# Head norms inside the last differential step, layer 2's residual for tokens only, and tables of root and exponential loaded early

## The chip, the cores and the metric

The kernel runs on one core of a Trainium2 chip. The metric is the device time of one execution in microseconds (us). Engines are named as the profile names them: PE is TensorE, DVE is VectorE, ACT is ScalarE, POOL is GpSimd, and SP issues the DMAs.

## What is computed

Two blocks run one after the other over 512 tokens of width 1024, in fp32. The first is a two-layer block (Fourier and convolution heads, then a pooling mixer, a gated feed-forward after each). The second has two layers with an attention and a squared-relu MLP each, over the tokens and, in its first layer, over 256 context rows too. The change lies mostly in its second layer, whose attention is differential:

```python
def diff_weights(qblk, keys):
    s = jnp.einsum('bqhtd,bkhtd->bhtqk', qblk, keys).astype(jnp.float32) * scale
    p = jax.nn.softmax(s, axis=-1)
    return p[:, :, 0] - lam * p[:, :, 1]
...
def head_out(o):
    o32 = o.astype(jnp.float32)
    o32 = o32 * lax.rsqrt(jnp.mean(jnp.square(o32), axis=-1, keepdims=True) + SUBLN_EPS)
    o32 = o32 * subln_g * (1.0 - lam_init)
    return o32.astype(o.dtype).reshape(B, n, H * 2 * d) @ wo
...
for i in range(DEPTH):
    need_ctx = i < DEPTH - 1
    ...
    x = layer_norm(alpha * x + g1 * ax, ln1_g[i], ln1_b[i])
    fx = sqrelu_mlp(x * (1.0 + sc2) + sh2, mlp_w1[i], mlp_w2[i])
    x = layer_norm(alpha * x + g2 * fx, ln2_g[i], ln2_b[i])
    if need_ctx:
        ctx = layer_norm(alpha * ctx + cg1 * ac, ln1_g[i], ln1_b[i])
        ...
```

There are 8 heads (H) of two key halves of 64 (d), and 768 keys: 512 tokens and 256 context rows. `head_out` takes one root per token and head, over the 128 numbers of the head.

## The kernel before

**Products.** A product of fp32 matrices is three fp32r matmuls (high by high, low by high, high by low; `product`, L605). The weights come in blocks of 128x2048. SP streams them into a ring of three slots (`raw`), POOL splits every half block into its high part (L476) and its low part (L478) in the order of the program (`split_run`), and PE takes a block when both halves are split. A slot is loaded again when PE is done with it.

**Order.** Each engine's instructions stand in the order in which they are written; engines meet at semaphores (`when(name, n)` waits for the n-th signal of a name). There is no scheduler: what stands ahead on an engine is done first, waits included.

**Stages.** First block with norms n1 to n5, attention A with its out-projection, norm l1, MLP 0, norm l2, differential attention B, its out-projection `woB`, norm l3, MLP 1, norm l4, the store. A norm squares X on ACT (`norm_squares`, L1194), sums over partitions on PE (L638), takes the root on ACT (L1198), and DVE makes the scaled rows. `layernorm` also leaves a residual to POOL (`norm_residual`): eight multiplications by the kept scale (L582, signal `l2_y`) and eight of scale and shift (L585). In l2 both run over 768 columns, tokens and context. The kept scale is in `rstd`, and `rstd_r`, the buffer of one of the four key halves `kB`, lies in the same place; so ACT's `key_hi(1)` waits for the last `l2_y`.

**Attention B.** Four steps of two heads each (`diff_step`; PE has three in a loop and the last unrolled, ACT and DVE all four in a loop). A step makes keys, queries and values, then ten rounds u. In rounds 0 to 7 PE makes a unit's scores (L1138) beside the products of the step's values (L1115); DVE takes the maxima (L2108), ACT the exponentials (L1554), DVE the difference of the two halves (`finish`: L2084, L2092), PE turns it two rounds later (`diff_turn`, L1069), ACT copies the turned piece (`aT`), and PE multiplies it with the values (`diff_values`, L1077): head 0 of the step at u = 7, head 1 behind round 9. DVE's `take_values` (L1915) copies the result into `O`.

**Head norms.** They stand behind the last step, for the eight heads in one piece: DVE scales and clamps (L2121, L2125), ACT squares (L1568), PE sums with 64 matmuls of one column (L1163), DVE and ACT make the root and its inverse on a piece of 128x32 (`hnorm`, L2128 to L2138, with the flag for small heads), PE spreads each factor over 128 columns (L1171), DVE multiplies (L2142), ACT and DVE split the head into high and low parts, and PE starts `woB` with `dense`.

**Tables.** ACT's root and exponential need different tables. The compiler puts an ACT_TABLE_LOAD ahead of the first instruction that needs another table than the one loaded.

Of the kernel before, what the change touches and what calls it, by code (L numbers as in the profile page):

```python
# [22 lines left out]
ALU = mybir.AluOpType  # L23
# [58 lines left out]
TURNED_B = [[], [], [0], [1], [2], [3], [], [4], [5], [6, 7]]  # L82

# [78 lines left out]
def build(nc, ins, out):  # L162
    ctx = ExitStack()
    with ctx:
# [23 lines left out]
        for late, early in (("oB_small", "cd"), ("oB_t", "cy"), ("oB_sq", "csq"), ("oB_ms", "cmu"), ("oB_n", "crstd"),  # L188
                            ("oB_b", "cvar")):
            shared[late] = (early, 4)  # L190
        share("y", {n: KT for n in norms if n not in ("n3", "n5")})
# [169 lines left out]
        kB = [[k012[:, 0, :], k012[:, 1, :]], [k012[:, 2, :], rstd_r[:, :]]]  # L361
        ps = ctx.enter_context(nc.psum_tensor("ps", [P, 8, 512], F32))
# [6 lines left out]
        def window(n):  # L369

            return (max(0, n - 1), min(QT, n + 2)) if n < QT else (0, 0)

# [97 lines left out]
        def _(pool):  # L470
# [106 lines left out]
            def norm_residual(name, use, cols):  # L577

                width = sum(n for _, n in cols)
                pool.wait_ge(*when(f"{name}_kept", 1))  # L580
                for i in range(KT):
                    pool.tensor_tensor(X[:, i, 0:width], X[:, i, 0:width], rstd[:, 0:width], ALU.mult).then_inc(sem(f"{name}_y"), 1)  # L582
# [9 lines left out]
            norm_residual("l2", 2, X_CTX)  # L592
            split_run(ring_end(B_QKV + 2), ring_end(B_ML1 + 2))
# [5 lines left out]
        def _(pe):  # L599
# [507 lines left out]
            def diff_step(st, last):  # L1107
# [42 lines left out]
                if not last:  # L1150
                    query_product(st + 1, 1)
                diff_values(1, 8 * st + 7, 2 * st + 1)

# [6 lines left out]
            for h in range(8):  # L1160
                pe.wait_ge(*when("oB_sq", h + 1))
                for t in range(QT):
                    mm = pe.matmul(ps[:, 4, h * QT + t:h * QT + t + 1], tmp[:, h % 4, t * P:(t + 1) * P], ones[:, 0:1],  # L1163
                                   start=True, stop=True)
                mm.then_inc(sem("oB_ms"), 1)
            pe.wait_ge(*when("oB_r", 2))
            for h in range(8):
                if h >= 4:
                    pe.wait_ge(*when("oB_n", h - 3))
                for t in range(QT):  # L1170
                    mm = pe.matmul(ps[:, 4 + h % 4, t * P:(t + 1) * P],  # L1171
                                   hnorm[:, 1, h * QT + t:h * QT + t + 1].to_broadcast([P, P]), ident[:, :], start=True, stop=True)
                mm.then_inc(sem("oB_b"), 1)
            dense("woB", B_WOB, X_ONLY, "OB_split")
# [6 lines left out]
        def _(act):  # L1181
# [3 lines left out]
            def norm_squares(name, src, ready, before, each, width):  # L1185

                for k in range(KT):
# [192 lines left out]

            act.wait_ge(*when("tables", 16 * 4))
# [113 lines left out]
            with act.Fori(0, 4) as st:  # L1495
# [15 lines left out]
                def key_hi(m):  # L1511
# [5 lines left out]
                    if m == 1:  # L1517
                        act.wait_ge(*when("l2_y", KT))
# [27 lines left out]
                for u in range(10):  # L1546
                    if u < 8:

                        act.wait_ge(*when("turnB", 8 * st + u + (2 if u < 2 else 1)))
                        for t in range(2):  # L1550
# [4 lines left out]
                                           accum_out=c[:, 2 + t:3 + t]).then_inc(sem("sB_free"), 1)  # L1555
                    if u in V_COPIES:
                        take_heads_values(V_COPIES[u])

                    for v_u in TURNED_B[u]:
# [6 lines left out]
            for h in range(8):  # L1566
                act.wait_ge(*when("oB_t", h + 1))
                act.activation(tmp[:, h % 4, 0:T], tmp[:, h % 4, 0:T], ACT.Square).then_inc(sem("oB_sq"), 1)  # L1568
            act.wait_ge(*when("oB_flag", 1))
            act.activation(hnorm[:, 1, :], hnorm[:, 1, :], ACT.Sqrt, scale=1.0 / P, bias=epsr[:, 2:3]).then_inc(sem("oB_std"), 1)  # L1570
            for h in range(8):
                act.wait_ge(*when("oB_n", h + 1))
                copy(Ahi[:, h, 0:T], O[:, h, 0:T]).then_inc(sem("OB_hi"), 1)
            layernorm("l3", X_ONLY, 3)
# [5 lines left out]
        def _(dve):  # L1580
# [39 lines left out]
            def layernorm(name, cols, use):  # L1620
# [9 lines left out]
                if use is not None:  # L1630
                    for nth, part in enumerate(PASSES[name]):
                        for k in range(KT + 2):
# [3 lines left out]
                            if k >= 2:  # L1636
                                split_lo_modulated(name, nth, k - 2, use, cols)
                    dve.tensor_copy(rstd[:, 0:width], norm_scale(name, 0, width)).then_inc(sem(f"{name}_kept"), 1)
# [26 lines left out]

            s = v("sink", 0, 16)
# [377 lines left out]
            with dve.Fori(0, 4) as st:  # L2044
# [56 lines left out]
                for u in range(9):  # L2101
# [10 lines left out]
                    if u == 7:  # L2112
                        take_values(0)
                take_values(1)

            dve.wait_ge(*when("oB", 9))
            for i in range(9):
                if i < 8:
                    if i >= 4:
                        dve.wait_ge(*when("oB_ms", i - 3))  # L2120
                    dve.tensor_scalar(tmp[:, i % 4, 0:T], O[:, i, 0:T], SUB_SCALE, SUB_CLAMP, ALU.mult, ALU.min).then_inc(sem("oB_small"), 1)  # L2121
                if i >= 1:
                    h = i - 1
                    dve.wait_ge(*when("oB_small", h + 1))
                    dve.tensor_scalar(tmp[:, h % 4, 0:T], tmp[:, h % 4, 0:T], -SUB_CLAMP, None, ALU.max).then_inc(sem("oB_t"), 1)  # L2125

            dve.wait_ge(*when("oB_ms", 8))
            dve.tensor_tensor(hnorm[:, 1, :], ps[:, 4, 0:8 * QT], over0[:, :], ALU.mult).then_inc(sem("oB_own"), 1)  # L2128
            dve.wait_ge(*when("oB_own", 1))
            dve.tensor_tensor(hnorm[:, 1, :], hnorm[:, 1, :], over0[:, :], ALU.mult).then_inc(sem("oB_own"), 1)  # L2130
            dve.wait_ge(*when("oB_own", 2))
            dve.tensor_scalar(hnorm[:, 0, :], hnorm[:, 1, :], SUB_OVER, None, ALU.is_lt).then_inc(sem("oB_flag"), 1)
            dve.wait_ge(*when("oB_std", 1))
            dve.tensor_tensor(hnorm[:, 0, :], hnorm[:, 0, :], over0[:, :], ALU.mult).then_inc(sem("oB_own"), 1)
            dve.reciprocal(hnorm[:, 1, :], hnorm[:, 1, :]).then_inc(sem("oB_r"), 1)
            dve.wait_ge(*when("oB_r", 1))
            dve.wait_ge(*when("oB_own", 3))
            dve.tensor_tensor(hnorm[:, 1, :], hnorm[:, 1, :], hnorm[:, 0, :], ALU.mult).then_inc(sem("oB_r"), 1)  # L2138
            for i in range(9):
                if i < 8:  # L2140
                    dve.wait_ge(*when("oB_b", i + 1))
                    dve.scalar_tensor_tensor(out=O[:, i, 0:T], in0=O[:, i, 0:T], scalar=lamt[:, 6:7], in1=ps[:, 4 + i % 4, :],  # L2142
                                             op0=ALU.mult, op1=ALU.mult).then_inc(sem("oB_n"), 1)
                if i >= 1:
                    split_lo("OB_split", "OB_hi", i - 1, O[:, i - 1, 0:T], T)
# [123 lines left out]
```

## Time and profile before

| what | value |
|---|---|
| median of 3 runs | 2805.6 us (2800.45 to 2809.15) |
| the profiled execution | 2805.51 us |
| its span | 2803.5 us |
| PE busy | 2641.2 us, 94% |
| DVE, ACT, POOL busy | 1274.7 (45%), 651.8 (23%), 1326.3 us (47%) |
| mean granted clock of PE | 0.971 of 2.4 GHz |

The span is counted from the first to the last instruction. A granted clock of 1.00 is 2.4 GHz and 0.50 is 1.2 GHz. In a timeline each line is a run of like instructions: start and length in us, engine, line, operation, what it writes and reads, how many. In brackets stands the time for which the engine was idle before it, and what released it. A matmul of fp32 numbers counts as two. In this profile attention B's step 0 starts at about 2050, step 3 at about 2285, and woB at 2361.

### The profile page before, as it was taken

Reading aid. Unit: us, or ns where it says so; the run is one execution under the profiler, and the core shown is the slowest. Engines: PE = TensorE matmul, PEld = TensorE weight load, DVE = VectorE, ACT = ScalarE, POOL = GpSimd, SP = SyncE. Lnnn points to the kernel's source line nnn. Section 1 sums busy time; section 2 is a strip of 40 time slices with the busy share of each in tenths; the row PEclk is TensorE's granted clock in tenths of the full one; section 3 lists DMA queues with packets and bytes.
Section 4 is the critical chain, followed back from the end, with each engine's and each line's share of the span. In section 5 each row is a group of like instructions: output and inputs, shape, how many; then the busy total and the mean of one; then the engine's idle time right before and its main releaser. Section 6 shows DMA issues by size and latency. Waiting matters only on the chain.

```text
span 2803.5 us, 38699 instructions
## 1 busy us (share of the span) xinstructions
PE 2641.2 (94%) x14444; PEld 2125.2 (76%) x14444; DVE 1274.7 (45%) x1897; ACT 651.8 (23%) x1223; POOL 1326.3 (47%) x862
## 2 busy tenths in 40 slices
PE   7989999999999989889989999999889998899997
PEld 6667777777777768656868888888678887678886
DVE  6941222253222235454354444444676663455455
ACT  2220000031000023577131000000255552211112
POOL 6356555535555553133545333333262221676661
PEclk9999999999999999999999999999899998999998
DMA  5124444434444431000111111111111100222221
GB/s 188 49 79 155 150 144 148 145 102 154 139 146 146 146 128 61 31 1 2 50 41 57 61 61 61 60 60 60 34 43 45 44 31 23 86 95 93 94 97 53
DMA packets 67370, 235.59 MB, mean 84 GB/s; under 512 B 8144, under 2 KB 9552, under 8 KB 67152
## 3 DMA queue, kind: packets, MB, share of 16 engines
q1 hardware_dynamic: 65792, 233.64, 25.2%
q8 instruction: 64, 1.05, 0.2%
q10 hardware_dynamic: 1488, 0.69, 0.1%
q14 instruction: 26, 0.21, 0.0%
HBM read 232.21 MB, written 2.10 MB: 84 GB/s over the span
## 4 chain that ended last, share of the span: by engine, by line
PE 82%; DVE 9%; issue 4%; POOL 2%; ACT 2%; DMA 1%; DVEq 0%; SPq 0%; ACTq 0%; POOLq 0%
PE ps L605 64%; PE ps L1138 2%; PE ps L798 2%; PE ps L1077 2%; PE ps L760 2%; PE ps L1115 2%; PE ps L1003 1%; PE ps L989 1%; POOL X L582 1%; DVE X L2015 1%; PE ps L724 1%; DVE Alo L1615 1%; DMA raw<-in_stream 1%; DVE tmp L1608 1%; PE ps L1069 1%
## 5 line engine op out<-in xcount | busy, mean ns | idle before, releaser
L476 POOL TENSOR_SCALAR whi<-raw 128x1024 fp32r<-128x1024 f32 x332 | 361.3, 1088 | 1165.0 <-DMA raw<-in_stream 1164.7
L478 POOL TENSOR_TENSOR wlo<-raw,whi 128x1024 fp32r<-128x1024 f32 x332 | 807.7, 2433 | 27.7
L605 PE MATMUL ps<-Ahi,whi 128*128 128x512 f32 (+1 forms) x2128 | 730.8, 375 | 37.1 <-DVE Alo L1615 17.7
L605 PE MATMUL ps<-Alo,whi 128*128 128x512 f32 (+1 forms) x2128 | 720.3, 370 | 0.0
L605 PE MATMUL ps<-Ahi,wlo 128*128 128x512 f32 (+1 forms) x2128 | 718.4, 369 | 0.0
L605 PEld LDWEIGHTS ps<-Ahi,whi 128*128 128x128 f32 x2128 | 375.8, 190 | 127.6 <-issue 21.5
L605 PEld LDWEIGHTS ps<-Alo,whi 128*128 128x128 f32 x2128 | 377.1, 191 | 66.6 <-issue 0.7
L605 PEld LDWEIGHTS ps<-Ahi,wlo 128*128 128x128 f32 x2128 | 375.0, 190 | 69.2
L605 PE MATMUL ps<-hhi,whi 128*128 128x512 f32 x1120 | 373.7, 370 | 20.5 <-DVE X L2015 19.3
L605 PE MATMUL ps<-hhi,wlo 128*128 128x512 f32 x1120 | 373.5, 370 | 0.0
L605 PE MATMUL ps<-hlo,whi 128*128 128x512 f32 x1120 | 370.7, 368 | 0.0
L2015 DVE SCALAR_TENSOR_TENSOR X<-ps,modT,X 128x512 f32<-128x512 f32 (+1 forms) x384 | 237.2, 654 | 91.1 <-PE ps L605 89.8
L2001 DVE TENSOR_TENSOR tmp<-tmp 128x768 f32<-128x768 f32 (+1 forms) x64 | 83.0, 1300 | 388.2 <-ACT tmp L1477 369.1
L1778 DVE TENSOR_TENSOR tmp<-ps,tmp 128x512 f32<-128x512 f32 x44 | 28.7, 687 | 488.9 <-PE ps L605 488.9
L605 PEld LDWEIGHTS ps<-hhi,whi 128*128 128x128 f32 x1120 | 192.5, 188 | 66.4 <-DVE X L2015 25.7
L605 PEld LDWEIGHTS ps<-hlo,whi 128*128 128x128 f32 x1120 | 192.3, 188 | 39.4
L605 PEld LDWEIGHTS ps<-hhi,wlo 128*128 128x128 f32 x1120 | 192.4, 188 | 38.5
L1477 ACT ACTIVATE tmp<-ps 128x512 f32<-128x512 f32 x96 | 47.1, 525 | 675.3 <-PE ps L605 673.0
L1183 ACT ACTIVATE arena<-ps 128x256 f32<-128x256 f32 (+5 forms) x196 | 102.6, 542 | 314.4 <-PE ps L798 157.3
L1791 DVE TENSOR_TENSOR X<-ps,X 128x512 f32<-128x512 f32 x176 | 121.6, 691 | 98.8 <-PE ps L605 95.2
L1183 ACT ACTIVATE hhi<-tmp 128x512 fp32r<-128x512 f32 (+1 forms) x108 | 74.7, 698 | 311.4 <-DVE tmp L1778 226.1
L575 POOL TENSOR_SCALAR tmp<-tmp,sm 128x256 f32<-128x256 f32 (+2 forms) x96 | 63.0, 658 | 148.7 <-DVE sm L1970 148.6
(276 smaller groups left out, 2787.1 us busy)
## 6 DMA issues: line engine op xcount, KB each, us to landing
raw<-in_stream SPq DMA_DIRECT2D x428, 512.0 KB, 3.8
X<-in_xT SPq DMA_DIRECT2D x2, 1024.0 KB, 6.4
arena<-in_dft SPq DMA_DIRECT2D x1, 2048.0 KB, 16.7
out_xT<-X SPq DMA_DIRECT2D x2, 1024.0 KB, 4.3
X<-in_ctxT SPq DMA_DIRECT2D x1, 1024.0 KB, 19.1
w<-in_stream SPq DMA_DIRECT2D x2, 512.0 KB, 4.2
vec<-in_vec SPq DMA_DIRECT2D x1, 364.5 KB, 7.5
arena<-in_fmap SPq DMA_DIRECT2D x1, 256.0 KB, 12.2
```

Source lines behind the costliest of these rows:

```text
L476: pool.tensor_scalar(whi[:, s, part], raw[:, s, part], 1.0, 1.0, ALU.mult, ALU.mult).then_inc(sem("w_hi"), 1)
L478: pool.tensor_tensor(wlo[:, s, part], raw[:, s, part], whi[:, s, part], ALU.subtract).then_inc(sem("w_split"), 1)
L575: pool.tensor_scalar(prob, prob, sm[:, u % 8, 2:3], 1.0, ALU.mult, ALU.mult).then_inc(sem("pA"), 1)
L605: mm = pe.matmul(dst[c], w[:, b % RING, off:off + P], rhs(k, part, c0, n), start=(k == 0 and w is whi and part == 0), stop=(k == kn - 1 an ...
L760: mm = pe.matmul(ps[:, WOUT_BANK[j], :], w[:, at:at + P], a[:, k, 0:T], start=(k == 0 and w is hi and a is Ahi), stop=(k == KT - 1 and w i ...
L798: mm = pe.matmul(ps[ADA_GROUP * g:ADA_GROUP * (g + 1), 6 + e, 0:256], csil[:, k, first:first + ADA_GROUP], raw[:, at % RING, k * 256:(k + ...
L1077: mm = pe.matmul(ps[:, 6, :], vB[:, t, hh * P:(hh + 1) * P], aT[:, t, :], start=(t == 0), stop=(t == NTT - 1))
L1115: mm = pe.matmul(ps[:, 6 + t % 2, 0:256], a[:, k, t * P:(t + 1) * P], w[:, (B_QKV + 2) % RING, k * 256:(k + 1) * 256], start=(k == 0 and a ...
L1183: return act.activation(dst, src, ACT.Copy, scale=scale)
L1791: dve.tensor_tensor(X[:, m, 0:T], ps[:, 4 + m % 2, :], X[:, m, 0:T], ALU.add).then_inc(sem(f"{name}_dfree"), 1)
L2001: dve.tensor_tensor(tmp[:, j, 0:width], r, r, ALU.mult).then_inc(sem(f"{name}_mul"), 1)
L2015: mm = dve.scalar_tensor_tensor(out=X[:, m, c0:c0 + n], in0=ps[:, 4 + len(cols) * (m % (4 // len(cols))) + c, 0:n], scalar=mod(l, 5, m, c) ...
```

## The change

1. **l2's residual for tokens only.** DVE copies 512 columns of the scale into X's context columns, which nothing reads any more (`kept_l2`), after the modulated rows are made, and not into `rstd`. POOL multiplies 512 columns instead of 768. ACT's `key_hi(1)` has no wait for `l2_y`.
2. **Head norms inside the last step.** POOL scales, clamps and squares heads 0 to 5 (`EARLY`): heads 0 to 3 between the splits of the last two blocks of step 3's weights, heads 4 and 5 behind them and behind step 3's fourth unit of scores; only then come the splits of woB. PE sums the six heads with 24 matmuls of 32x128 at u = 7, turns the sums at u = 8, waits for the factors (`oB_r`) and spreads heads 0 to 2 ahead of the second values, heads 3 to 5 behind them. ACT and DVE have the last step unrolled too. DVE takes the first values at u = 8, behind `finish(7)`, then makes the six heads' factors and norms heads 0 to 2, then takes the second values. woB's first two blocks go k by k, with the sums, the turn and the spreading of heads 6 and 7 behind k = 1, 2 and 4; its last two blocks as before.
3. **Tables.** ACT loads the root's table at the start of every norm's squares, the exponential's at the start of attention A, and the root's at u = 8 of the last step.
4. DVE fills the columns of ones that the new sums use, at the start of the program.

The core of the diff, POOL first, then PE, ACT and DVE:

```diff
-            norm_residual("l2", 2, X_CTX)
-            split_run(ring_end(B_QKV + 2), ring_end(B_ML1 + 2))
+            norm_residual("l2", 2, X_ONLY)
+            split_run(ring_end(B_QKV + 2), B_QKV + 11)
+            for h in range(EARLY):
+                pool.wait_ge(*when("oB", h + 2))
...
+                if h == 4:
+                    pool.wait_ge(*when("sB", 16 * 3 + 8))
+                head = O[:, h, 0:T].rearrange("p (a n) -> p a n", a=2)
+                pool.tensor_scalar(square(h), head, SUB_SCALE, SUB_CLAMP, ALU.mult, ALU.min).then_inc(sem("oB_early"), 1)
...
+                pool.tensor_scalar(square(h), square(h), -SUB_CLAMP, None, ALU.max).then_inc(sem("oB_early"), 1)
...
+                pool.tensor_tensor(square(h), square(h), square(h), ALU.mult).then_inc(sem("oB_early"), 1)
+                if h == 3:
+                    split_run(B_QKV + 11, B_WOB)
+            split_run(B_WOB, ring_end(B_ML1 + 2))
...
-                if not last:
+                    if u == 7 and last:
+                        heads_sums(range(EARLY), 7)
+                    if u == 8 and last:
+                        heads_turned(range(EARLY), 7)
+                if last:
+                    pe.wait_ge(*when("oB_r", 2))
+                    for h in range(3):
+                        head_scale(h)
+                else:
                     query_product(st + 1, 1)
                 diff_values(1, 8 * st + 7, 2 * st + 1)
...
+            def heads_sums(heads, bank):
+                for h in heads:
+                    if h < EARLY:
+                        pe.wait_ge(*when("oB_early", 3 * h + 3))
+                    else:
+                        pe.wait_ge(*when("oB_sq", h - EARLY + 1))
+                    for t in range(QT):
+                        mm = pe.matmul(ps[32 * t:32 * t + 32, bank, 0:P], one_of(h), square(h)[:, t // 2, t % 2 * P:t % 2 * P + P],
+                                       start=(h == heads[0]), stop=(h == heads[-1]), skip_group_check=True)
...
-            dense("woB", B_WOB, X_ONLY, "OB_split")
+            pe.wait_ge(*when("oB_n", 3))
+            for h in range(3, EARLY):
+                head_scale(h)
+            for k in range(KT):
...
+                if k == 1:
+                    pe.wait_ge(*when("oB", 9))
+                    heads_sums(range(EARLY, 8), 6)
+                if k == 2:
+                    heads_turned(range(EARLY, 8), 6)
+                if k == 4:
...
+                    for h in range(EARLY, 8):
+                        head_scale(h)
...
             def norm_squares(name, src, ready, before, each, width):
+                act.preload_act_table(ACT.Sqrt)
...
-                    if m == 1:
-                        act.wait_ge(*when("l2_y", KT))
...
+                    if u == 8 and last:
+                        act.preload_act_table(ACT.Sqrt)
...
-                    if u == 7:
+                    if u == (8 if last else 7):
                         take_values(0)
+                if last:
+                    early_heads()
                 take_values(1)
...
+            def early_heads():
+                heads_inverse(True, ps[:, 7, P:P + EARLY * QT])
+                for h in range(3):
+                    head_normed(h)
+                head_small(0)
+                for h in range(2):
+                    head_lo(h)
```

POOL's order behind l2's residual, before; `whi` and `wlo` are the split weights, and from here to l3 only splits follow, in a loop:

```order
L582 TENSOR_TENSOR X<-X,rstd 128x768 x8
L585 TENSOR_SCALAR X<-X,rg,rb 128x768 x8
L494 UNCONDITIONAL_BRANCH
L494 ISA
L476 TENSOR_SCALAR whi<-raw 128x1024
L477 ISA
L478 TENSOR_TENSOR wlo<-raw,whi 128x1024
```

After, from head 3's square to the splits of woB's first block (`arena` holds the heads, X's context columns take the squares of heads 0 to 3):

```order
L631 TENSOR_SCALAR X<-arena 128x2x256
L633 TENSOR_SCALAR X<-X 128x2x256
L635 TENSOR_TENSOR X<-X 128x2x256
L501 TENSOR_SCALAR whi<-raw 128x1024
L503 TENSOR_TENSOR wlo<-raw,whi 128x1024
L501 TENSOR_SCALAR whi<-raw 128x1024
L503 TENSOR_TENSOR wlo<-raw,whi 128x1024
L631 TENSOR_SCALAR arena<-arena 128x512
L633 TENSOR_SCALAR arena<-arena 128x512
L635 TENSOR_TENSOR arena<-arena 128x512
L631 TENSOR_SCALAR arena<-arena 128x512
L633 TENSOR_SCALAR arena<-arena 128x512
```

The splits of step 3's last block stand between two pieces of squares, and woB's blocks, which before followed at once as their loads landed, come behind head 5's square.

PE's order in the tail, before, from the last unit's scores to the first products of woB:

```order
L1138 MATMUL ps<-k_71,q_72 128x384 x4
L1138 MATMUL ps<-rstd_r,q_72 128x384 x4
L1077 MATMUL ps<-arena 128x512 x6
L1069 MATMUL ps<-ident,std 128x128 x6
L1069 MATMUL ps<-ident,tmp 128x128 x12
L1077 MATMUL ps<-arena 128x512 x6
L1163 MATMUL ps<-ones,tmp 128x1 x32
L1171 MATMUL ps<-ident,hnorm 128x128 x32
```

After, the same stretch (L1122 are the values, L1114 the turns, L1215 the sums, L1223 their turn, L1229 the spreading of the factors):

```order
L1122 MATMUL ps<-arena 128x512 x6
L1114 MATMUL ps<-ident,std 128x128 x6
L1215 MATMUL ps<-X,vec 32x128 x16
L1215 MATMUL ps<-arena,vec 32x128 x8
L1114 MATMUL ps<-ident,tmp 128x128 x6
L1223 MATMUL ps<-ident,std 128x24
L1114 MATMUL ps<-ident,tmp 128x128 x6
L1229 MATMUL ps<-ident,hnorm 128x128 x12
L1122 MATMUL ps<-arena 128x512 x6
L1229 MATMUL ps<-ident,hnorm 128x128 x12
```

The sums and the factors moved ahead of the second values and between the turns; heads 6 and 7 are left for woB's first half.

## Rows read from the trace of the kernel before

**Rows 1.** The page, part 4: share of the chain that ended last, by engine.

```profile
PE 82%; DVE 9%; issue 4%; POOL 2%; ACT 2%; DMA 1%; DVEq 0%; SPq 0%; ACTq 0%; POOLq 0%
```

**Rows 2.** Timelines where the differential attention starts: start, us, engine, line, operation, count, [idle <-releaser].

```profile
2042.15 15.28 POOL L582 TENSOR_TENSOR X<-X,rstd 128x768 f32<-128x768 f32 x8
...
2052.33 0.70 DVE L1911 TENSOR_TENSOR ps<-ps,tmp 128x512 f32<-128x512 f32 x1
...
2057.52 0.80 ACT L1183 ACTIVATE k<-ps 64x768 fp32r<-64x768 f32 x1 [8.09 <-POOL X L582]
...
2061.23 2.92 PE L1138 MATMUL ps<-k,q 128*128 128x384 f32 x8 [8.25 <-DVE rstd_r L2065]
...
2135.30 0.81 ACT L1183 ACTIVATE k<-ps 64x768 fp32r<-64x768 f32 x1 [2.88 <-DVE ps L1911]
...
2428.82 11.82 POOL L582 TENSOR_TENSOR X<-X,rstd 128x512 f32<-128x512 f32 x8 [16.19 <-DVE rstd L1638]
```

**Rows 3.** Timelines of VectorE and GpSimd at the end of step 2.

```profile
2241.21 1.01 DVE L2092 SCALAR_TENSOR_TENSOR tmp<-tmp,sm 128x768 f32<-128x768 f32 x1
...
2246.84 3.26 DVE L2092 SCALAR_TENSOR_TENSOR tmp<-tmp,sm 128x768 f32<-128x768 f32 x1
...
2246.89 2.40 POOL L478 TENSOR_TENSOR wlo<-raw,whi 128x1024 fp32r<-128x1024 f32 x1
```

**Rows 4.** Timelines of TensorE, VectorE and GpSimd in step 3.

```profile
2287.84 1.66 PE L1138 MATMUL ps<-k,q 128*128 128x384 f32 x8 [0.83 <-DVE rstd_r L2065]
...
2299.82 1.82 DVE L2108 TENSOR_REDUCE sm<-ps 128x1 f32<-128x768 f32 x2 [0.16 <-PE ps L1138]
...
2303.32 1.82 DVE L2108 TENSOR_REDUCE sm<-ps 128x1 f32<-128x768 f32 x2 [0.18 <-PE ps L1138]
...
2316.69 1.04 POOL L476 TENSOR_SCALAR whi<-raw 128x1024 fp32r<-128x1024 f32 x1 [24.31 <-DMA raw<-in_stream]
```

**Rows 5.** TensorE's timeline in the tail; last, the chain of waits (start, us, what).

```profile
2314.32 5.31 PE L1077 MATMUL ps<-arena 128*128 128x512 f32 x12
...
2320.63 0.85 PE L1069 MATMUL ps<-ident,std 128*128 128x128 f32 x6 [0.99 <-ACT arena L1183]
...
2326.93 8.21 PE L1077 MATMUL ps<-arena 128*128 128x512 f32 x12 [0.90 <-ACT arena L1183]
...
2337.85 12.41 PE L1163 MATMUL ps<-ones,tmp 128*128 128x1 f32 x64 [2.71 <-ACT tmp L1568]
...
2352.05 9.51 PE L1171 MATMUL ps<-ident,hnorm 128*128 128x128 f32 x64 [1.80 <-DVE hnorm L2138]
...
2361.57 43.53 PE ps L605 x192
```

**Rows 6.** Windows (busy us of PE, PEld, DVE, ACT, POOL, PEclk, DMA, GB/s); VectorE's timeline.

```profile
2320.00:2325.00 5.00, 2.88 (x15) 2.30 (x16) 4.43 (x5) 2.11 (x3) 3.53 (x3) 0.74 0.00 0
...
2325.00:2330.00 5.00, 4.10 (x9) 2.13 (x8) 0.00 (x0) 0.81 (x1) 0.00 (x0) 0.50 0.00 0
...
2350.00:2355.00 5.00, 3.20 (x16) 3.12 (x16) 1.96 (x7) 0.37 (x2) 0.00 (x0) 0.50 0.00 0
...
2350.29 0.19 DVE L2128 TENSOR_TENSOR hnorm<-ps,over 128x32 f32<-128x32 f32 x1 [5.73 <-PE ps L1163]
```

**Rows 7.** Timelines of TensorE and ScalarE in n5, l1 and l3.

```profile
1032.07 1.99 PE L638 MATMUL ps<-tmp,ones 128*32 128x128 f32 x32 [0.15 <-ACT tmp L1194]
...
1033.59 1.28 ACT L1198 ACT_TABLE_LOAD   x1
...
1034.89 0.37 ACT L1198 ACTIVATE std<-ps,epsr 128x128 f32<-128x128 f32 x1
...
1421.12 1.28 ACT L1198 ACT_TABLE_LOAD   x1
...
2407.05 0.28 ACT L1183 ACTIVATE std<-ps 128x128 f32<-128x128 f32 x1 [42.20 <-PE ps L638]
...
2409.30 4.81 ACT L1194 ACTIVATE tmp<-X 128x512 f32<-128x512 f32 x8 [1.97 <-DVE X L1626]
```

More of the change, by code:

```diff
@@ L82 @@
 TURNED_B = [[], [], [0], [1], [2], [3], [], [4], [5], [6, 7]]
+EARLY = 6
+NORM_BANK = (7, 2, 3, 7, 4, 5, 6, 7)
 X_ONLY = [(0, T)]
@@ L1158, in _ @@
             diff_step(3, True)
[L1160 to L1173, printed above, removed]
@@ L1175, in _ @@
+            pe.wait_ge(*when("oB_n", 8))
+            for i in (2, 3):
+                columns("woB_done", [(SPLITS[B_WOB + i], B_WOB + i)], X_ONLY, [[ps[:, 2 * i + j, :]] for j in range(2)])
             layernorm("l3", X_ONLY, "woB_evac", 0)
@@ L1492, in _, with heads_row, diff_step @@
             layernorm("l2", X_CTX, 2)
-            with act.Fori(0, 4) as st:
+            def heads_row(nth):
+                act.wait_ge(*when("oB_ms", nth))
+                copy(std[:, 0:P], ps[:, 8 - nth, 0:P]).then_inc(sem("oB_row"), 1)
+            def diff_step(st, last):
                 b = 3 * st + B_QKV
@@ L1555, in _ @@
                                            accum_out=c[:, 2 + t:3 + t]).then_inc(sem("sB_free"), 1)
+                    if u == 8 and last:
+                        act.preload_act_table(ACT.Sqrt)
                     if u in V_COPIES:
                         take_heads_values(V_COPIES[u])
+                    if u == 9 and last:
+                        heads_row(1)
                     for v_u in TURNED_B[u]:
@@ L2041, in _, with diff_step @@
             layernorm("l2", X_CTX, 2)
-            with dve.Fori(0, 4) as st:
+            def diff_step(st, last):
                 def turned(r, bank, scale):
@@ L2134, in _, with heads_inverse @@
[L2134 to L2145, printed above, removed]
+            def heads_inverse(early, sums):
+                part = head_columns(early)
+                own, r, nth = (0, 0, 1) if early else (3, 2, 2)
+                flags, roots_h, over = hnorm[:, 0, part], hnorm[:, 1, part], over0[:, part]
+                dve.wait_ge(*when("oB_col", nth))
+                dve.tensor_tensor(roots_h, sums, over, ALU.mult).then_inc(sem("oB_own"), 1)
+                dve.wait_ge(*when("oB_own", own + 1))
+                dve.tensor_tensor(roots_h, roots_h, over, ALU.mult).then_inc(sem("oB_own"), 1)
+                dve.wait_ge(*when("oB_own", own + 2))
+                dve.tensor_scalar(flags, roots_h, SUB_OVER, None, ALU.is_lt).then_inc(sem("oB_flag"), 1)
+                dve.wait_ge(*when("oB_std", nth))
+                dve.tensor_tensor(flags, flags, over, ALU.mult).then_inc(sem("oB_own"), 1)
+                dve.reciprocal(roots_h, roots_h).then_inc(sem("oB_r"), 1)
+                dve.wait_ge(*when("oB_r", r + 1))
+                dve.wait_ge(*when("oB_own", own + 3))
+                dve.tensor_tensor(roots_h, roots_h, flags, ALU.mult).then_inc(sem("oB_r"), 1)
@@ new lines, in early_heads @@
+            def early_heads():
+                heads_inverse(True, ps[:, 7, P:P + EARLY * QT])
+                for h in range(3):
+                    head_normed(h)
+                head_small(0)
+                for h in range(2):
+                    head_lo(h)
+            with dve.Fori(0, 3) as st:
+                diff_step(st, False)
+            diff_step(3, True)
+            head_small(1)
+            head_normed(3)
+            head_lo(2)
+            for h in (4, 5):
+                head_normed(h)
@@ L2146, in _ @@
+            for h in (3, 4, 5):
+                head_lo(h)
+            heads_inverse(False, ps[:, 6, P:P + (8 - EARLY) * QT])
+            for h in range(EARLY, 8):
+                head_normed(h)
+            for h in range(EARLY, 8):
+                head_lo(h)
             dve.wait_ge(*when("l2_res", KT))
```

110 lines of the change are left out of this document (87 added, 23 removed).

## The prediction, made before the changed kernel ran

> **What bounds the kernel now.** I read the shares of the chain that ended last first: TensorE carries 82% of it [rows 1], so an edit is worth only the time in which TensorE stands, or runs at its lower clock. The profiled run took 2805.51 us, 2.0 of it outside its span of 2803.5, and the median of the runs is 2805.6; the sum below is made against 2805.5 and needs no correction for the median. A measurement of this kernel can tell about 0.3%, 8.4 us, from no change.
>
> Then I read the three places that the diff touches. First the start of the differential attention: TensorE stands 8.25 us ahead of the first scores, behind the keys [rows 2]; ScalarE's copy of the second key half had waited 8.09 us, and its releaser is GpSimd's residual (eight multiplications of 768 columns, 15.28 us). Second the tail of the last step, from 2314 to 2361: turns, values, sums and scales for the head norms one behind the other, TensorE busy for 2.88 of 5 us and then granted 0.50, the 1.2 GHz level, from 2325 on, and again where the heads are scaled [rows 5, 6]. Third the norms, where a load of ScalarE's table stands between the last square and the root [rows 7].
>
> **Layer 2's residual.** The copies of the key halves no longer wait for GpSimd. What is late next shows in step 1, where there is no residual: the same copy's releaser is VectorE's L1911. In step 0 that operation ends at 2052.33 + 0.70 = 2053.03, and the copy started at 2057.52 [rows 2]: 4.5 us, and all that follows is a chain. The new copy of the scale on VectorE lies in TensorE's long stretch of products ahead of it and costs nothing; if that cover were gone it would be one operation of 512 columns, under 1 us. GpSimd's multiplications go from 15.28 to the 11.82 of layer 3's residual [rows 2]; the rest of the residual then runs beside the first unit, and one collision with it can cost a multiplication, 11.82 / 8 = 1.5. So 4.5, with 3.0 as its low end.
>
> **What a collision costs.** GpSimd gets twelve operations for heads 0 to 3 in step 2 and six for heads 4 and 5 in step 3, and the splits of woB's first three blocks move behind them. [Rows 3] show the price: VectorE's subtraction L2092, whose sources both lie in SBUF, takes 1.01 us alone; beside GpSimd's split it takes 3.26, from 2246.84 until the split's 2.40 and a handover are over. An extra 2.25 is the upper end, nothing the lower end, and half of GpSimd's 2.40 is the middle, since an instruction is met at any point of its run: 1.2. A unit of the step hides little of it: VectorE idles 0.18 ahead of a unit's maxima [rows 4].
>
> **Step 2.** The squares of four heads are short (two scalar operations of at most the 1.04 of a split's first half, and one product of 1.5). Four units meet one each, at half of about 1.0, so 4 x 0.5 = 2.0, less 4 x 0.18, leaves 1.3 on VectorE. TensorE has the next unit's products to do meanwhile; I allow 0.6 for that, two thirds of one of the maxima (1.82 for two [rows 4]), with 0 as its other end. So 0.7 us is lost (0 to 3.0: two of the largest collisions, less the rest). **Between steps 2 and 3** the split of woB's first block no longer stands in the way of the keys; TensorE waited 0.83 for them [rows 4], and more than that can't be won: 0.8.
>
> **Step 3.** GpSimd starts heads 4 and 5 after the fourth unit's scores, about 2300: 2 x (2 x 1.0 + 1.5) = 7, then six half blocks of 1.04 + 2.40, 21 more. So it is busy to about 2328, where before it stood for 24.31 us and came back at 2316.69 [rows 3, 4]. Units 4 to 7 collide once each: 4 x 1.2 - 4 x 0.18 = 4.1 on VectorE, less the same 0.6: 3.5. The first values (L1077) end at 2314.32 + 5.31 - 0.8 = 2318.8 without that [rows 5], and at 2322.3 with it.
>
> From there the new order is added up: one turn 0.85 [rows 5]; 24 sums at the price of layernorm's short matmuls, 1.99 / 32 = 0.062, 1.5 [rows 7]; the copy of their row 0.28 [rows 7]; one more turn 0.85; the six small operations from 2350.29 until the scales start at 2352.05, root included, 1.8 [rows 5, 6]; six other handovers of some 0.2 (the 0.18 above), 1.2. That is 6.4, and 2328.7. Three of the small operations read SBUF alone and can meet a split each: 3 x 1.2 = 3.6, so the factors are there at 2332.3. TensorE waits for them ahead of its second values, and ends its wait cold: two heads' scales took 3.20 at 0.50 [rows 6], 1.6 each, against (9.51 - 3.20) / 6 = 1.05 afterwards [rows 5]. Three heads at 1.6 are 4.8, to 2337.1. The second values took 8.21 mostly cold and the first 5.31 warm [rows 5]; the clock comes back inside them, so 6.0, to 2343.1. Heads 3 to 5 are 3 x 1.05 = 3.2, and woB starts at 2346.3 instead of 2361.57: 15.3 earlier. The 12.41 of sums over 64 matmuls of one column, the waits on either side of it and the eight scales are what is replaced [rows 5]. Inside woB's 43.53 come heads 6 and 7: eight sums 0.5, a turn 0.1, two scales 2.1, together 2.7; their row, root and factors on ScalarE and VectorE have the products of k = 2 to 4 of the first two blocks in front of them, 43.53 x 3 / 16 = 8.2, and hide. The tail gives 15.3 - 2.7 = 12.6. The loads on SP keep their order, and one that waits for a split comes later by as much; woB's last block, load and splits, has 10 us of products in front of it, and hides.
>
> **Tables.** In n5 the sums end at 1032.07 + 1.99 = 1034.06 and the root starts at 1034.89, straight behind the load [rows 7]: 0.8 won. In layer 1's norm the load stands likewise between the last square and the root [rows 7]; its sum still has to be made after that square, so of the 1.28 I take 0.4, half of n5's (0 to 1.28). The other norms' loads fit where ScalarE stands. In l3 and l4 the change adds a load that wasn't needed: the row's copy ends at 2407.33, a load of 1.28 ends at 2408.61, and the first square starts at 2409.30 [rows 7], so it fits, with 0.7 to spare. The exponential's early load stands ahead of a wait. Sum 1.2.
>
> The Trainium skill, in "ScalarE: Activation LUTs", section "What ACT_TABLE_LOAD costs", speaks against these two loads: a switch costs the load and a drain, 2.66 us in all. By it each of the two would end 0.7 late and the sum would be 1.2 - 1.4 = -0.2. The rows have the load at 1.28 and the root 0.02 behind it, with no drain after it; whether one lies ahead of a load no row here shows.
>
> **The sum.** 4.5 - 0.7 + 12.6 (the 0.8 between the steps is in it) + 1.2 = 17.6, so 2805.5 - 17.6 = 2788.
>
> **Rivals.**
> - No collisions: the short squares fall between VectorE's operations. Against it is [rows 3], for it that maxima and values read PSUM. Then 3.5 + 3.6 + 0.7 come back: 2780. Chance 0.17.
> - Collisions at the upper end: 2.25 in each of four units, 4 x 2.07 - 0.6 = 7.7 instead of 3.5; 2.4 instead of 1.2 for each small operation, 3.6 more; the second values at 8.21, 2.2 more; heads 3 to 5 cold, 1.65 more. 11.7 of the 17.6 are gone: 2800, within 0.3%. This is also what it would look like if the change does not do what it says, the wait for the last norms merely standing ahead of the second values. Chance 0.19.
> - The two unneeded loads late by 0.7 each, as a longer switch would make them: 2789. Chance 0.05.
> - Slower, by the clock: if TensorE waits so long for VectorE within the units that it drops to 1.2 GHz there. [...] Then four units of step 3 and four of step 2 double, 14 each, and the first values cost 5.3 more: 14 + 5.3 - 3.5 and 14 - 0.7 are 29 worse than the forecast, 2817. Against it is that there is one operation a unit of the kind that collides at length. Chance 0.07.
>
> **How the numbers follow.** The forecast has 0.52 and 2788; its own range is 2783 to 2794. The range runs from no collisions, 2780 less 1 for l1's other end, to the upper collisions: 2779 to 2800. Faster by over 0.3% (under 2797.1) hold the forecast, no collisions and the late loads, 0.74; within 0.3% the upper collisions, 0.19; slower 0.07.
>
> **What would show it.** Right: the second key copy at once behind L1911 with no wait on GpSimd, and some 4 us less standing ahead of the first scores; L2092 at 2 to 3 us in units 4 to 7 of step 3; TensorE waiting ahead of the scales of heads 0 to 2, at 0.50; woB beginning 15 us earlier counted from the first scores of step 0, and lasting 46. Wrong: L2092 at 1.01 all through (then 2780), the factors for heads 0 to 5 some 22 us after the first values' end and not 10 (then the tail gives nothing), or the granted clock below 1.00 in units 4 to 7.

## The result, and the profile after

The changed kernel took 2780.11 us (median of 4 runs, 2774.5 to 2781.92) against 2803.3 (4 runs): a ratio of 0.9907, interval 0.9895 to 0.992, some 26 us; the medians lie 23.2 apart. Measured again (5 runs), the same kernel took 2783.81 against 2804.8: 0.9926 (0.9912 to 0.9939), some 21 us. The forecast was 17.6 us. So the way was right, and the size was short by some 3 to 9 us.

The page of the changed kernel; the first line is the busy time by engine, the second the chain that ended last, which answers to [rows 1]:

```profile
PE 2627.3 (95%) x14448; PEld 2112.1 (76%) x14448; DVE 1275.1 (46%) x1893; ACT 651.1 (23%) x1222; POOL 1355.4 (49%) x880
...
PE 84%; DVE 8%; issue 3%; ACT 2%; POOL 1%; DMA 1%; DVEq 0%; SPq 0%; ACTq 0%; POOLq 0%
```

TensorE has about as many instructions (14444 before) and is busy for 13.9 us less; the span is 24.3 us shorter (2779.2, profiled run 2781.07). Where the 24.3 went is read between milestones of the two traces, in us:

| stretch | before | after | difference |
|---|---|---|---|
| start to l2's root | 2008.29 | 2009.39 | +1.1 |
| to step 0's first scores | 52.94 | 47.14 | -5.8 |
| to step 1's first scores | 77.79 | 74.87 | -2.9 |
| to step 3's first scores | 148.82 | 148.03 | -0.8 |
| to the first values of step 3 | 26.48 | 26.44 | 0.0 |
| to woB's first product | 47.00 | 28.06 | -18.9 |
| to l3's root | 53.49 | 56.48 | +3.0 |
| to the end of the span | 388.69 | 388.79 | +0.1 |

The 47.00 is what one of four traces of the old tail shows. It is 47.4 in `e_warm`, but 44.9 in `e_tables` and 43.4 in `e_l2`, where the second values took 5.4 us and not 8.2 or more. So up to 3.6 of the 18.9 hang on the clock that this one execution was granted: 0.50 from 2325 to 2330, while `e_l2` still had 1.00 from 2319 to 2324.

Step 0 (timelines of ScalarE and TensorE after; they answer to [rows 2]): the second key copy now follows VectorE's L2038 (L1911 of before), and TensorE stood for 2.45 us instead of 8.25. Its first unit took 1.68 instead of 2.92: the clock had stayed up (granted 1.00 from 2056.5 to 2061; before, 0.50 from 2061 to 2066).

```profile
2052.82 0.81 ACT L1276 ACTIVATE k<-ps 64x768 fp32r<-64x768 f32 x1 [2.82 <-DVE ps L2038]
...
2056.53 1.68 PE L1183 MATMUL ps<-k,q 128*128 128x384 f32 x8 [2.45 <-DVE rstd_r L2192]
```

The tail (TensorE's timeline after; it answers to [rows 5]): first values, 24 sums, the wait for the factors, heads 0 to 2, second values, heads 3 to 5.

```profile
2305.87 5.31 PE L1122 MATMUL ps<-arena 128*128 128x512 f32 x12
...
2313.01 1.08 PE L1215 MATMUL ps<-X,vec 128*32 128x128 f32 x32
2313.91 0.62 PE L1215 MATMUL ps<-arena,vec 128*32 128x128 f32 x16
...
2321.64 4.71 PE L1229 MATMUL ps<-ident,hnorm 128*128 128x128 f32 x24 [5.48 <-DVE hnorm L2261]
2326.18 5.32 PE L1122 MATMUL ps<-arena 128*128 128x512 f32 x12
2331.34 2.84 PE L1229 MATMUL ps<-ident,hnorm 128*128 128x128 f32 x24
```

The three heads' scales behind the wait took 4.71, the three later ones 2.84. The windows after (same columns as [rows 6]) show why: the clock granted was 0.50 there, behind 5 us in which TensorE was busy for 1.16.

```profile
2315.00:2320.00 5.00, 1.16 (x12) 0.92 (x9) 4.45 (x7) 1.94 (x3) 4.83 (x4) 0.85 0.02 5
2320.00:2325.00 5.00, 3.36 (x15) 3.36 (x16) 2.33 (x2) 0.47 (x1) 4.91 (x3) 0.50 0.00 0
```

Collisions after (VectorE's and GpSimd's timelines, step 3; they answer to [rows 3]): beside the first scalar operation of a square (L631) the subtraction L2219 takes its 1.01, and only beside a split's L503 does it take 2.63, 1.59 and 3.22 (units 5, 6 and 7). The small operations of the factors meet two splits and take 2.2 each, where one alone takes 0.19 [rows 6].

```profile
2292.21 1.93 POOL L631 TENSOR_SCALAR arena<-arena 128x512 f32<-128x512 f32 x1 [50.44 <-PE ps L1183]
...
2303.26 2.39 POOL L503 TENSOR_TENSOR wlo<-raw,whi 128x1024 fp32r<-128x1024 f32 x1
...
2311.60 2.36 POOL L503 TENSOR_TENSOR wlo<-raw,whi 128x1024 fp32r<-128x1024 f32 x1
```

```profile
2293.11 1.01 DVE L2219 SCALAR_TENSOR_TENSOR std<-tmp,sm,std 128x768 f32<-128x768 f32 x1
...
2303.82 2.63 DVE L2219 SCALAR_TENSOR_TENSOR std<-tmp,sm,std 128x768 f32<-128x768 f32 x1
...
2311.56 3.22 DVE L2219 SCALAR_TENSOR_TENSOR tmp<-tmp,sm 128x768 f32<-128x768 f32 x1
...
2315.94 2.21 DVE L2255 TENSOR_SCALAR hnorm<-hnorm 128x24 f32<-128x24 f32 x1
...
2319.40 2.19 DVE L2261 TENSOR_TENSOR hnorm<-hnorm 128x24 f32<-128x24 f32 x1
```

### The profile page after: what moved, and what is told of

Same layout as the page of the kernel before. It is cut to its first block, busy times and chain, and to the rows that moved or that the text cites. A ratio compares the mean times of both kernels' runs of the same rounds, so it can differ in the third digit from the quotient of the medians.

```text
span 2779.2 us, 38625 instructions
## 1 busy us (share of the span) xinstructions
PE 2627.3 (95%) x14448; PEld 2112.1 (76%) x14448; DVE 1275.1 (46%) x1893; ACT 651.1 (23%) x1222; POOL 1355.4 (49%) x880
## 4 chain that ended last, share of the span: by engine, by line
PE 84%; DVE 8%; issue 3%; ACT 2%; POOL 1%; DMA 1%; DVEq 0%; SPq 0%; ACTq 0%; POOLq 0%
PE ps L650 66%; PE ps L1160 2%; PE ps L1183 2%; PE ps L1048 2%; PE ps L843 2%; PE ps L805 2%; PE ps L1122 1%; PE ps L1034 1%; DVE X L2142 1%; PE ps L769 1%; PE ps L1114 1%; DVE Alo L1734 1%; PE ps L683 1%; DVE tmp L1727 1%; DVE X L1745 1%
## 5 line engine op out<-in xcount | busy, mean ns | idle before, releaser
L503 POOL TENSOR_TENSOR wlo<-raw,whi 128x1024 fp32r<-128x1024 f32 x332 | 808.9, 2437 | 27.7
```

What stands on the lines that cost most here:

```text
L503: pool.tensor_tensor(wlo[:, s, part], raw[:, s, part], whi[:, s, part], ALU.subtract).then_inc(sem("w_split"), 1)
```

## The experiments

### One part at a time

`e_l2`: the kernel before with part 1.

```diff
-            norm_residual("l2", 2, X_CTX)
+            norm_residual("l2", 2, X_ONLY)
...
-                    if m == 1:
-                        act.wait_ge(*when("l2_y", KT))
...
```

> Part 1 alone: layer 2's residual for tokens only, no wait of the keys for it; nothing else is changed. Theory (the wait and the clock it costs): the first scores come some 5 us earlier, and the first unit runs at the full clock, scores 1.7 us instead of 2.92 and values' products 1.9 instead of 3.88, so that step 1 starts some 8 to 9 us earlier counted from layer 2's root; the whole is 7 to 9 us faster. Rival (the wait alone, as the forecast had it): 4.5 us. Second rival (another wait takes its place): under 2 us.

2793.29 us (10 runs) against 2802.9: 0.9972 (0.9962 to 0.9981), 7.9 us (5.3 to 10.7, which leaves the first rival's 4.5 out). TensorE's timeline of this kernel, the first two units:

```profile
2054.33 1.65 PE L1144 MATMUL ps<-k,q 128*128 128x384 f32 x8 [2.46 <-DVE rstd_r L2074]
2058.69 1.56 PE L1144 MATMUL ps<-k,q 128*128 128x384 f32 x8
```

Step 1 starts 120.7 us behind l2's root instead of 130.7, and the first unit is warm: the theory. Of this trace's 10.0, 7.0 lie ahead of the first scores and 3.0 in step 0.

`e_tables`: the kernel before with part 3 (without the load at u = 8, which belongs to the new last step).

```diff
             def norm_squares(name, src, ready, before, each, width):
+                act.preload_act_table(ACT.Sqrt)
...
+            act.preload_act_table(ACT.Exp)
             act.wait_ge(*when("tables", 16 * 4))
```

> Part 3 alone: the root's table at the start of every norm's squares and the exponential's at the start of attention A; nothing else is changed. Theory: 0.4 to 1.4 us faster by the five norms of the first block and 0.4 in layer 1's norm, and the loads that weren't needed, in l3 and l4, end ahead of the first square, so 1 to 2 us less in all, under what the timing can tell. Rival (a switch costs 2.66 us): the first squares of l3 and l4 come 0.7 late each, and the sum is 0.

2804.06 us (10 runs) against 2802.9: 1.0006 (0.9997 to 1.0016). The interval runs from 0.8 us faster to 4.5 slower: the theory's 1 to 2 us are not in it, and a loss can't be told either. ScalarE's timeline at l3 shows that the load not needed cost nothing either: the first square starts 1.97 behind the end of the row's copy, as in [rows 7].

```profile
2405.14 0.28 ACT L1183 ACTIVATE std<-ps 128x128 f32<-128x128 f32 x1 [42.23 <-PE ps L638]
2405.44 1.28 ACT L1187 ACT_TABLE_LOAD   x1
2407.39 4.82 ACT L1195 ACTIVATE tmp<-X 128x512 f32<-128x512 f32 x8 [0.67 <-DVE X L1628]
```

`e_heads`: the changed kernel without parts 1 and 3.

```diff
-            norm_residual("l2", 2, X_ONLY)
+            norm_residual("l2", 2, X_CTX)
...
+                    if m == 1:
+                        act.wait_ge(*when("l2_y", KT))
...
-                act.preload_act_table(ACT.Sqrt)
...
```

> Part 2 alone: head norms inside the last step; layer 2's residual over 768 columns with its wait, and no early tables at the norms. Theory (collisions are met while TensorE is ahead): step 3's first values start as long after its first scores as before (26.5 us), woB starts about 19 us earlier counted from them, and lasts 2.9 longer, so 16 to 17 us faster. Rival (the forecast's collisions): 3.5 us later first values, 12 to 13 us faster.

2786.66 us (4 runs) against 2802.9: 0.995 (0.9931 to 0.9968), 14 us, with an interval (9 to 19 us) that holds both sizes. TensorE's timeline of `e_heads` tells them apart: the first values start 26.4 us behind step 3's first scores, as before, so no unit is longer; woB starts 29.1 behind them instead of 47.0 (43.4 to 47.4 in the four traces of the old tail).

```profile
2310.49 5.31 PE L1118 MATMUL ps<-arena 128*128 128x512 f32 x12
...
2326.26 5.49 PE L1225 MATMUL ps<-ident,hnorm 128*128 128x128 f32 x24 [5.48 <-DVE hnorm L2252]
```

The parts alone give 7.9, -1.2 and some 16 or 14 (by trace or by time), 21 to 23 together. The change gives 21 to 26.

### The clock in step 0

`e_warm`: the kernel before, its wait filled.

```diff
+                if warm:
+                    pe.wait_ge(*when("qkB_lo", 4 * st + 2))
+                for _ in range(WARM if warm else 0):
+                    pe.matmul(ps[:, 3, 0:256], Ahi[:, 0, 0:P], whi[:, (B_QKV + 2) % RING, 0:256], start=True, stop=True,
+                              skip_group_check=True)
                 pe.wait_ge(*when("qkB_lo", 4 * st + 4))
```

> The kernel before, with 64 matmuls of 256 columns that nothing reads put into TensorE's wait ahead of step 0's first scores (step 0 is unrolled on TensorE for that). The wait for the residual stays. Theory (part of what part 1 gives back is clock): ScalarE's second key copy waits for GpSimd as before, the first scores start as before, but the scores take about 1.7 us instead of 2.92 and the values' products 1.9 instead of 3.88, so that step 1 starts some 3 us earlier. Rival (the first unit is long for another reason, for example collisions with the residual): both stay as they were, and nothing is won.

ScalarE waits for the residual as long as before, and TensorE is busy meanwhile; the first unit is warm (timelines of ScalarE and TensorE of `e_warm`):

```profile
2058.54 0.81 ACT L1191 ACTIVATE k<-ps 64x768 fp32r<-64x768 f32 x1 [8.21 <-POOL X L582]
...
2062.18 1.66 PE L1145 MATMUL ps<-k,q 128*128 128x384 f32 x8 [0.73 <-DVE rstd_r L2073]
```

The granted clock is 1.00 from 2062 to 2067. Step 0 takes 75.07 us instead of 77.79, 2.7 less without a shorter wait. So the clock was a price of its own, as the theory has it. The timing is 2802.76 against 2802.9 (0.9998, 0.9988 to 1.0007): it can't tell 2.7 from nothing, so this rests on the trace.

### Collisions

`e_twice`: every square made twice on GpSimd.

```diff
-                pool.wait_ge(*when("oB_early", 3 * h + 1))
...
+                for twice in range(2):
+                    at_sq = 6 * h + 3 * twice
...
+                    pool.wait_ge(*when("oB_early", at_sq + 1))
```

> The changed kernel, with every square on GpSimd made twice: 36 operations instead of 18 (the result is the same). Theory (GpSimd pays for these collisions, VectorE hardly does): steps 2 and 3 take as long as in the changed kernel within 0.5 us up to the first values; the splits of woB come some 10 us later and hit the chain of factors instead of units 6 and 7, so the whole moves by less than 3 us. Rival (the forecast's price of a collision, 0.5 to 1.2 a unit): step 2 and step 3 longer by 1 to 4 us each.

2780.75 us (5 runs) against 2803.43: 0.9919 (0.9905 to 0.9933), as the changed kernel. Step 1 to step 2 takes 74.5 us in both, step 2 to step 3 73.6 and 73.5, the first values come 26.4 behind step 3's first scores in both. The squares cost VectorE nothing that reaches TensorE, and the splits, pushed behind the last unit, leave L2223 (L2219 of the change) at 1.0. The rival falls.

`e_hold`: the splits from woB's second block on held until the factors are made.

```diff
-            split_run(B_WOB, ring_end(B_ML1 + 2))
+            split_block(B_WOB)
+            pool.wait_ge(*when("oB_r", 2))
+            split_run(B_WOB + 1, ring_end(B_ML1 + 2))
```

> The changed kernel, with GpSimd's splits from woB's second block on held back until the factors of heads 0 to 5 are made. Theory (collisions with the splits lengthen the chain of factors): the small operations that took 2.2 us take 0.2, the last subtraction L2219 about 1 instead of 3.2, TensorE's wait for the factors falls from 5.5 to some 1.5 us, the scales run nearer the full clock, and woB starts 4 to 6 us earlier counted from the first values; 4 to 6 us faster than the change. Rival (the chain is long by itself, by handovers): the wait stays above 4 us and nothing is won. Third: the held split makes woB wait for its second block and it is slower.

2777.39 us (5 runs) against 2803.43: 0.9904 (0.9889 to 0.9918). TensorE's wait falls from 5.48 to 1.75 and woB starts 24.2 behind the first values instead of 28.1: 3.9 us, of which 3.7 are the wait. The 4 to 6 us over the whole are not shown: the two kernels were not timed together, and their medians lie 2.7 apart. The scales stay at 4.57, still cold (TensorE's timeline of `e_hold`):

```profile
2317.00 4.57 PE L1231 MATMUL ps<-ident,hnorm 128*128 128x128 f32 x24 [1.75 <-DVE hnorm L2263]
2321.41 5.32 PE L1124 MATMUL ps<-arena 128*128 128x512 f32 x12
2326.56 2.84 PE L1231 MATMUL ps<-ident,hnorm 128*128 128x128 f32 x24
```

`e_front`: the first two splits of woB back ahead of heads 4 and 5.

```diff
-                    split_run(B_QKV + 11, B_WOB)
-            split_run(B_WOB, ring_end(B_ML1 + 2))
+                    split_run(B_QKV + 11, B_WOB + 2)
+            pool.wait_ge(*when("oB_r", 2))
+            split_run(B_WOB + 2, ring_end(B_ML1 + 2))
```

> The changed kernel with the splits of woB's first two blocks back where they were, ahead of the squares of heads 4 and 5, and the third block's split held until the factors are made; TensorE's order as in the change. Theory: the keys of step 3 meet the splits again and step 3 starts 0.8 us later counted from step 2; from the squares of head 5 on VectorE meets nothing, L2219 takes about 1 us in the last units and the factors are made some 4 us earlier, so that woB starts 23.5 to 25 us after the first values began instead of 28.1: 2 to 4 us less than the changed kernel. Rival (the wait comes from elsewhere): 28 us stay, and 1 us is lost.

2777.36 us (4 runs) against 2804.8: 0.9899 (0.9884 to 0.9915). Step 2 to step 3 takes 74.6 us instead of the change's 73.5, the price of a split beside the keys; woB starts 24.2 behind the first values. Both were expected. The whole, against the changed kernel timed with it (2783.81), is 6.4 us less by the medians and 2.9 by the traces from l2's root to l3's root (381.3 and 384.2), where 2 to 4 were expected. Both kernels say the same of the wait for the factors: 3.7 of its 5.5 us are splits met by small operations.

### The order of the tail

`e_order`: the second values ahead of the wait.

```diff
+                if not last:
+                    query_product(st + 1, 1)
+                diff_values(1, 8 * st + 7, 2 * st + 1)
                 if last:
                     pe.wait_ge(*when("oB_r", 2))
                     for h in range(3):
                         head_scale(h)
-                else:
-                    query_product(st + 1, 1)
-                diff_values(1, 8 * st + 7, 2 * st + 1)
```

> The changed kernel, with TensorE's second values (L1122 of the last step) ahead of its wait for the factors and of the scales of heads 0 to 2, and not behind them. Theory (the wait is paid because nothing stands beside it): the second values, 5.3 us, fill the wait of 5.5, woB starts some 5 us earlier counted from the first values, 5 us faster than the change. Rival (heads 0 to 2 are then late for woB's first products): woB's start moves, but it waits for VectorE inside, and under 2 us remain.

2776.09 us (5 runs) against 2803.43: 0.9902 (0.9889 to 0.9916). The values fill the wait, the scales run at the full clock (granted 1.00 from 2323 to 2326), and woB starts 22.8 behind the first values, 5.2 earlier than in the change; woB lasts 46.7 us in both, so nothing is lost again inside it (TensorE's timeline of `e_order`):

```profile
2318.10 5.42 PE L1122 MATMUL ps<-arena 128*128 128x512 f32 x12 [0.90 <-ACT arena L1276]
2323.35 2.84 PE L1229 MATMUL ps<-ident,hnorm 128*128 128x128 f32 x24
2327.03 2.94 PE L1229 MATMUL ps<-ident,hnorm 128*128 128x128 f32 x24 [0.84 <-DVE arena L2265]
```

`e_both`: the edits of `e_hold` and `e_order` together.

> Both of the two: the splits held back, and the second values ahead of the factors. Theory: the second values cover the factors already when the collisions are there, so holding the splits adds at most 1 to 2 us: 5 to 7 us faster than the change. Rival (both waits add up): 9 to 11 us faster than the change.

2777.13 us (5 runs) against 2803.43: 0.9908 (0.9894 to 0.9921), no better than either. It fell short of both expectations: woB starts 24.6 behind the first values, later than with the order alone. The held split now meets the heads' low parts (VectorE's and TensorE's timelines of `e_both`), two of which take 4.32 instead of 1.29, and woB waits for them:

```profile
2323.12 4.32 DVE L1705 TENSOR_TENSOR Alo<-arena,Ahi 128x512 fp32r<-128x512 f32 x2
```

```profile
2324.69 0.50 PE L652 MATMUL ps<-Ahi,whi 128*128 128x512 f32 x1 [1.48 <-DVE Alo L1705]
```

The last three kernels were timed together: the changed kernel, the better order, and that order without the early tables.

> The changed kernel once more, as the partner of the three others of this call: 2777 to 2783 us. Theory and rival differ only on the others.

> The kernel with the second values ahead of the wait for the factors, once more, beside the changed kernel. Theory (the trace's 5.2 us between the first values and woB's start are worth as much at the end): 4 to 6 us less than the changed kernel in the same call. Rival (part of it is lost again inside woB): 0 to 2 us less.

> The same order of the second values, without the early tables at the norms and at attention A. Theory (early tables give 1 us or less, under what the timing can tell): within 2 us of the kernel with them. Rival (they are worth the forecast's 1.2 and more): 2 us or more slower than it.

`e_order_nt` is `e_order` with the preloads at the norms and at attention A taken out. The changed kernel took 2783.81 us (5 runs, 0.9926), just above what was expected, `e_order2` 2776.05 (4 runs, 0.9896, 0.988 to 0.9911), `e_order_nt` 2774.45 (4 runs, 0.9891, 0.9876 to 0.9906). The order is worth 5 to 6 us in the traces (22.8 in both traces of that order against 28.1 and 28.9 from the first values to woB), and 4 to 8 by the medians. The tables are worth nothing that shows, as in `e_tables`.

## Why the prediction was right or wrong

**Layer 2's residual: the mechanism was right, the size was not.** The term was 4.5 and measured 8.7 in the trace of after and 7.9 by `e_l2`. Two things were left out. The clock: [rows 2] have the first unit at 2.92, and the sum took the wait out and left the unit as it was, though the prediction counted the cold clock in the tail; `e_warm` puts it at 2.7, the trace of after at 2.9. And the path in front of the copy is shorter too: VectorE's last step ahead of it (L1911, then L2038) ends 44.7 us behind l2's root before and 43.3 after, and 0.9 of the 1.4 is one operation (L1908, then L2035) that took 1.59 before and 0.68 after; what the rest comes from is open. The forecast held that end for fixed. The clock's share is not safe: the shorter wait of 2.5 us sometimes still costs it. TensorE's timeline in the repeat of the changed kernel shows it, and there the term is 6.5:

```profile
2054.51 2.70 PE L1183 MATMUL ps<-k,q 128*128 128x384 f32 x8 [2.54 <-DVE rstd_r L2192]
```

In the ten traces with part 1, step 1 starts 120.7 to 125.0 us behind l2's root: five are 8.7 to 10.0 us below the 130.7 of before, five some 6.

**Collisions in steps 2 and 3: wrong.** The step that failed is the price of 3.5 us at the first values and 0.7 in step 2, with every unit meeting an operation of GpSimd at a price taken from a split. The traces show three errors. The squares' scalar operations don't hold VectorE as a split's L503 does (1.01 beside L631). The squares are longer than the bound of 1.04: 1.93 to 2.64 and 1.50 to 2.05 for the two scalar operations, so the splits came when only the subtractions of units 5 to 7 were left. And TensorE turns these units only behind the first values, 5.31 us of work that need units 0 to 3 only: the collision was there (2.63, 1.59, 3.22), and TensorE did not wait for it. With the last one gone, in `e_hold`, the chain of factors starts 9.63 us behind the first values' start as in the change. `e_twice` confirms the first point with twice the squares. The row that gave the price, [rows 3], is itself unit 7 of a step: that subtraction took 3.21 to 3.26 in all four steps of the kernel before, and in step 3 TensorE waited 0.51 us for it.

**Between steps 2 and 3: right.** 0.8 was forecast; step 1 to step 3 gained 0.8, and `e_front`, which puts the split back, loses 1.1.

**From the first values to woB: right.** By the prediction's sum 24.0 us lie between the first values' end and woB's start; it was 22.8 (2311.18 to 2333.93), so the forecast was a little too long. The factors were forecast 10.0 behind the values' end and came 10.5; the three cold scales at 4.8 and took 4.71; the second values at 6.0 and took 5.32. Heads 6 and 7 inside woB were forecast at 2.7 and cost 3.0. Splits beside the small operations were forecast at 3.6, three hits of 1.2, and `e_hold` and `e_front` find 3.7; it was two hits of 2.0, and one of them, L2255, has a single source in SBUF. Its terms ahead of the collisions add to 6.5, where the prediction has 6.4. The 24 sums came right by luck: 0.062 is the time of one matmul of L638 as the profile counts them, and it counts two for one of fp32 numbers, so by that price they are 3.0 us; they took 1.5 (2313.01 to 2314.53).

**Tables: not shown.** 1.2 was forecast. Where the loads stood, the gain is there in the trace of after: in n5 the root comes straight behind the sums (0.8 forecast), in l1 0.99 behind the last square instead of 1.31 (0.4 forecast). Why it does not reach the end is open: `e_tables` and `e_order_nt` find no gain over the whole. The stretch from n5's root to l1's root takes 385 to 390 us in the fourteen traces, and that spread hides a term of this size; the change's own trace lies at its upper end, with a granted clock of 0.83 (1220 to 1230) and 0.71 (1340 to 1350) where the kernel before had 1.00 and 0.86. The loads that were not needed fit, as [rows 7] said. The Trainium skill's 2.66 us for a switch ("ScalarE: Activation LUTs", "What ACT_TABLE_LOAD costs") would have put the first square of l3 later, and the rival of late loads (2789) rested on that; it starts 1.97 behind the copy with the load and without, so this trace has no drain there that costs time.

**The rivals.** "No collisions" (2780) came out on the number, but not by its mechanism: the collisions were there, in the factors at the price forecast, and elsewhere behind cover. Of its 7.8 us the 3.5 and the 0.7 came back, the 3.6 in the factors did not, and layer 2's residual gave 4.2 in their place, so the number was luck. The upper collisions (2800) fall with the first values, which came 26.4 us behind step 3's first scores as before. The slower case, units of 3.5 us that double at the lower clock, did not come near: the granted clock was 1.00 through units 4 to 7.

**Added up, in the two traces.** The 17.6 grow by 4.2 for the residual (8.7 for 4.5), 4.2 for the collisions that cost nothing (3.5 and 0.7) and 1.2 for the way from the first values to woB. They shrink by 0.3 for heads 6 and 7 and by 2.3 for the stretch of the tables, up to l2's root, where the forecast had 1.2 won and the traces have 1.1 lost. That is 24.6; the spans differ by 24.3.

## What to carry to other kernels

A wait that goes takes with it what it did to TensorE's clock: cost the first work behind it at the full clock, as one case, and at the lower, as the other. A collision between two engines counts only where something waits for the one that lost: follow the blocked instruction to its reader before it gets a price, and take the price from the same kind of operation. Where TensorE waits for a short chain of small operations, put work that is ready in front of that wait; here the second values ahead of the factors gave 5 us by moving one operation, and holding back the other engine as well gave nothing more.

## What the hardware showed that was not expected

- Ten traces hold the change's part 1. After a stand of 2.45 to 2.49 us ahead of the first scores these took 1.65 to 1.68 us in five of them; in the other five, with stands of 2.48 to 3.78, they took 1.85 to 2.93. What decides at 2.5 us no run here shows.
- GpSimd's scalar operations with a minimum or a maximum over 128x512 took at least 1.9 and 1.5 us in every trace, and the residual's multiply and add over the same size 0.76 (6.07 / 8). The square (L635) took 1.04, the residual's product 1.4 (11.03 / 8).
- VectorE's two-source subtraction ran at 1.01 us inside GpSimd's L631 and waited for the end of L503. The Trainium skill ("SBUF — State Buffer", "SBUF: two separate sides") has whichever of such a pair starts first keep the port, and the other block until it ends. The 2.63 agrees (VectorE began 0.56 behind L503). The 3.22 does not fit by who began: VectorE's record starts 0.04 ahead of L503's, and it waited all the same. Beside the scalar operation there was no waiting at all.
